# Turning a layer norm's rows on VectorE and through DRAM instead of on TensorE

## What was changed

The first layer norm's rows no longer go through TensorE. They go in four blocks c of 512 columns:

- VectorE transposes block c in squares behind the split of slot `LN_BLOCKED[c]` = 11, 12, 12, 13 into a buffer of its own (`ln_blocks`).
- SP saves it (`save_ln`) and fetches it (`fetch_ln`); these stand between the loads 15 to 19.
- ScalarE copies block c to `act_hi` in slot `LN_SPLIT[c]` = 15, 16, 16, 17, and VectorE subtracts for `act_lo` in the same slot.
- TensorE waits for block j before piece 16 + j of `c_q`, not for the whole before the first.

The rest is renumbering: the identity's load counts on `const_in`, five semaphores are used for two purposes (`land_in`), counts of `turned_l` and `rows_blocked` shift, and the 20 matmuls at the kernel's start go to four banks instead of one.

```diff
-LN_SLOT = 11
+LN_BLOCKED = (11, 12, 12, 13)
+LN_SPLIT = (15, 16, 16, 17)
...
+    ln_scratch = nc.dram_tensor("ln_scratch", (4, TT * QUADS, P, P), F32, kind="Internal").ap()
...
+    ln_blocks = [at(f"ln_blocks{i}", kb, [TT * QUADS, P]) for i, kb in enumerate((148, 152, 136, 140))]
+    ln_land = at("ln_land", 164, [4, 4 * T])
...
-            sp.dma_start(ident[:], identity).then_inc(ident_in, 16)
+            sp.dma_start(ident[:], identity).then_inc(const_in, 16)
...
-            loads(12, 20)
+            def save_ln(c):
+
+                sp.wait_ge(rows_blocked, c + 1)
+                sp.dma_start(ln_scratch[c].rearrange("m p e -> p m e"), ln_blocks[c][:]).then_inc(ln_out[c % 2], 16)
+
+            def fetch_ln(c):
+
+                sp.wait_ge(ln_out[c % 2], 16 * (c // 2 + 1))
+                for m in range(QUADS):
+                    src = ln_scratch[c, TT * m:TT * m + TT].rearrange("t (i a) e -> a (t i) e", i=QUADS)
+                    sp.dma_start(ln_land[SQ * m:SQ * m + SQ, c].rearrange("p (s e) -> p s e", e=P), src)\
+                        .then_inc(land_in[c], 16)
+
+            loads(12, 16)
+            save_ln(0)
+            loads(16, 17)
+            save_ln(1)
+            fetch_ln(0)
+            save_ln(2)
+            loads(17, 18)
+            fetch_ln(1)
+            save_ln(3)
+            fetch_ln(2)
+            loads(18, 19)
+            fetch_ln(3)
+            loads(19, 20)
             sp.wait_ge(h_done, 8)
...
+                for c in range(4):
+                    if n == LN_SPLIT[c]:
+                        act.wait_ge(land_in[c], 16 * QUADS)
+                        act.activation(squared(act_hi[:, 4 * c:4 * c + 4, :]), slices(ln_land[:, c]), ACT.Copy)\
+                           .then_inc(turned_h, 1)
...
-                if LN_SLOT < n <= LN_SLOT + 4:
-                    for b in (2 * (n - 1 - LN_SLOT), 2 * (n - 1 - LN_SLOT) + 1):
-                        turned_part(b, 0)
...
+                for c in range(4):
+                    if n == LN_BLOCKED[c]:
+                        dve.wait_ge(h_done, 4 + c + 1)
+                        for t in range(TT):
+                            squares(ln_blocks[c][:], t, h_tok[:, t, c * 512:(c + 1) * 512], rows_blocked)
+                    if n == LN_SPLIT[c]:
+                        dve.wait_ge(turned_h, c + 1)
+                        part = (slice(None), slice(4 * c, 4 * c + 4))
+                        dve.tensor_tensor(squared(act_lo[part]), slices(ln_land[:, c]),
+                                          squared(act_hi[part].bitcast(F32)), ALU.subtract).then_inc(turned_l, 1)
...
-                if LN_SLOT < n <= LN_SLOT + 4:
-                    for b in (2 * (n - 1 - LN_SLOT), 2 * (n - 1 - LN_SLOT) + 1):
-                        lo_of_turned(b, 0)
...
-                if LN_SLOT <= n < LN_SLOT + 4:
-                    for b in (2 * (n - LN_SLOT), 2 * (n - LN_SLOT) + 1):
-                        turn(b, h_tok, 0, h_done)
...
-                pe.matmul(side[3][:, 0:P], ones[:], ones[:], start=True, stop=True)
+                pe.matmul(side[j // 4 % 4][:, j % 4 * P:(j % 4 + 1) * P], ones[:], ones[:], start=True, stop=True)
...
-            pe.wait_ge(turned_l, 8)
-            t_phase("c_q", 4, 4, act_hi, act_lo)
+            pe.wait_ge(const_in, 16 * 8)
+            for j in range(4):
+                n = FIRST["c_q"] + j
+                pe.wait_ge(turned_l, j + 1)
+                t_piece(Nth(n), GROUP["c_q"], j, 4, act_hi, act_lo)
+                after(n)
```

More of the change, by code:

```diff
@@ L331, in encoder_program @@
         root_ready = sem("root_ready")
+        ln_out = [sem(f"ln_out{i}") for i in range(2)]
         h_done = sem("h_done")
@@ L393, in encoder_program @@
         ff_out = sem("ff_out")
-        ff_in = [sem(f"ff_in{i}") for i in range(5)]
+        land_in = [sem(f"land_in{i}") for i in range(5)]
         part_in = [sem(f"part_in{i}") for i in range(8)]
@@ L618, in save_c @@
             def save_c(j):
-                sp.wait_ge(rows_blocked, j + 1)
+                sp.wait_ge(rows_blocked, 4 + j + 1)
                 save(j, c_blocks[:, j], rows_out)
@@ L996, in root, with turned_part @@
                 act.activation(r, r, ACT.Sqrt).then_inc(root_ready, 1)
-            def turned_part(b, k0):
-                act.wait_ge(turned, k0 + b + 1)
+            def turned_part(b):
+                act.wait_ge(turned, b + 1)
                 t, k = b // 4, 4 * (b % 4)
@@ L1063, in slot @@
                     if i:
-                        act.wait_ge(rows_blocked, 2 + i)
+                        act.wait_ge(rows_blocked, 6 + i)
                     if i == F_ROWS:
@@ L1222, in _ @@
             for b in (0, 1, 2):
-                turned_part(b, 8)
+                turned_part(b)
             root(3)
-            turned_part(3, 8)
+            turned_part(3)
             load_table(ACT.Silu)
             for b in (4, 5, 6, 7):
-                turned_part(b, 8)
+                turned_part(b)
             def round_ff(c):
                 i = c if c < 2 else 2 + (c - 2) % 3
-                act.wait_ge(ff_in[i], 16 * QUADS * (1 if c < 2 else (c - 2) // 3 + 1))
+                act.wait_ge(land_in[i], 16 * QUADS * ((1 if c < 2 else (c - 2) // 3 + 1) + (i < 4)))
                 if c < 6:
@@ L1763, in _ @@
             norm_part(0, 1, z, ln1_rows, h_done)
-            lo_of_turned(0, 8)
+            lo_of_turned(0)
             norm_part(0, 2, z, ln1_rows, h_done)
-            lo_of_turned(1, 8)
+            lo_of_turned(1)
             norm_part(0, 3, z, ln1_rows, h_done)
-            lo_of_turned(2, 8)
+            lo_of_turned(2)
             dve.wait_ge(piece_used, n + 16)
             last_residual(g0 + 3, 3)
-            lo_of_turned(3, 8)
+            lo_of_turned(3)
             invert_root(3)
@@ L1784, in _ @@
             act_total(0)
-            lo_of_turned(4, 8)
+            lo_of_turned(4)
             norm_part(1, 2, z, ln1_rows, h_done)
-            lo_of_turned(5, 8)
+            lo_of_turned(5)
             norm_part(1, 3, z, ln1_rows, h_done)
-            lo_of_turned(6, 8)
-            lo_of_turned(7, 8)
+            lo_of_turned(6)
+            lo_of_turned(7)
             def lo_of_ff(c):
@@ L2140, in four_blocks, with turn @@
                 mm.then_inc(piece_used, 1)
-            def turn(b, src, k0, rows):
+            def turn(b):
                 t, k = b // 4, 4 * (b % 4)
-                if b == 0 and not k0:
-                    pe.wait_ge(ident_in, 16)
-                pe.wait_ge(rows, k0 + b + 1)
+                pe.wait_ge(h_done, 8 + b + 1)
                 if b >= 4:
-                    pe.wait_ge(turned_l, k0 + b - 3)
+                    pe.wait_ge(turned_l, 4 + b - 3)
                 for j in range(4):
-                    mm = pe.transpose(turn_bank(b)[:, j * P:(j + 1) * P], src[:, t, (k + j) * P:(k + j + 1) * P],
+                    mm = pe.transpose(turn_bank(b)[:, j * P:(j + 1) * P], z[:, t, (k + j) * P:(k + j + 1) * P],
                                       ident[:])
@@ L2314, in turn_first_tile @@
                 if q:
-                    turn(q - 1, z, 8, h_done)
+                    turn(q - 1)
             begin_group(GROUP["w_o"] + 3)
@@ L2329, in _ @@
                     if (t, q) in turn_after:
-                        turn(turn_after[t, q], z, 8, h_done)
+                        turn(turn_after[t, q])
             for j in range(4, 8):
```

17 lines of the change are left out of this document (8 added, 9 removed).

## The program it belongs to

```python
h = _layernorm(x, ln_emb_g, ln_emb_b)
for l in range(DEPTH):                       # DEPTH = 1
    proj = h @ w_in[l]
    (q_hg, i_hg, f_fw, f_bw, g_hg, c_q, c_kv, k_rope, q_mem, gates) = _split(proj, IN_SPLITS)
    ...
    y_mla = _mla_branch(c_q, c_kv, k_rope, cos, sin, ...)
    y_mem = _memory_branch(q_mem, mem, mem_w_kv[l])
    ...
    h = _layernorm(ALPHA * h + mix, ln1_g[l], ln1_b[l])
    ff = (jax.nn.silu(h @ w_ffn_gate[l]) * (h @ w_ffn_up[l])) @ w_ffn_down[l]
    h = _layernorm(ALPHA * h + ff, ln2_g[l], ln2_b[l])
```

## Baseline

| What | us |
|---|---|
| median of 3 runs | 1716.46 |
| lowest, highest | 1715.71, 1716.59 |
| the profiled execution, its own time | 1715.36 |
| its span in the trace | 1713.6 |

### Profiler output for the unedited kernel

One profiled execution on the slowest core, in us unless ns is written; L12 is line 12 of the kernel. 1 busy time (PEld: TensorE's weight loads), 2 busy tenths in 40 slices (PEclk: granted clock), 3 DMA queues, 4 the chain that ended last, 5 costly groups with the idle time before them and its releaser, 6 DMA issues.

```text
span 1713.6 us, 20425 instructions
## 1 busy us (share of the span) xinstructions
PE 1706.1 (100%) x8742; PEld 1416.2 (83%) x8742; DVE 1157.7 (68%) x996; ACT 812.5 (47%) x669; POOL 94.7 (6%) x87
## 2 busy tenths in 40 slices
PE   9999999999999999999999999999999999999999
PEld 8888888888878788888888888888888888888886
DVE  4764556677675746444666679888879798655445
ACT  4454555455444535444444526554555545443332
POOL 0000002213021300000000000000000000000000
PEclk9999999999999999999999999999999999999999
DMA  9666875555455567646888958778787876878553
GB/s 364 239 248 214 257 236 202 173 187 171 163 177 178 173 197 260 243 172 221 270 268 261 381 172 266 240 248 251 231 260 238 245 243 164 267 244 307 196 197 123
DMA packets 140250, 391.69 MB, mean 229 GB/s; under 512 B 9088, under 2 KB 60672, under 8 KB 125696
## 3 DMA queue, kind: packets, MB, share of 16 engines
q1 hardware_dynamic: 132448, 370.86, 64.5%
q0 software_dynamic: 2720, 10.49, 3.4%
q10 hardware_dynamic: 4992, 9.05, 1.4%
HBM read 361.91 MB, written 27.79 MB: 227 GB/s over the span
## 4 chain that ended last, share of the span: by engine, by line
PE 98%; DVE 1%; DMA 0%; issue 0%; ACT 0%; POOL 0%; DVEq 0%; POOLq 0%
PE pair L2089 21%; PE pair L2091 21%; PE pair L2090 21%; PE pair L2363 4%; PE pair L2364 4%; PE pair L2365 4%; PE pair L2063 3%; PE side L2343 3%; PE side L2344 3%; PE side L2345 3%; PE pair L2061 1%; PE pair L2343 1%; PE pair L2345 1%; PE pair L2344 1%; PE pair L2073 1%; PE side L2171 1%
## 5 line engine op out<-in xcount | busy, mean ns | idle before, releaser
L1348 DVE TENSOR_TENSOR weight_lo<-raw,weight_hi 128x2048 fp32r<-128x2048 f32 x210 | 482.1, 2298 | 417.8 <-ACT weight_hi L940 416.4
L940 ACT ACTIVATE weight_hi<-raw 128x2048 fp32r<-128x2048 f32 x210 | 402.4, 1916 | 535.5 <-DMA raw<-in_stream 535.2
L2089 PE MATMUL pair<-weight_hi,act_both 128*128 128x512 f32 x928 | 369.3, 398 | 0.6 <-DVE weight_lo L1348 0.6
L2091 PE MATMUL pair<-weight_hi,act_both 128*128 128x512 f32 x928 | 361.7, 390 | 0.0
L2090 PE MATMUL pair<-weight_lo,act_both 128*128 128x512 f32 x928 | 361.4, 389 | 0.0
L2089 PEld LDWEIGHTS pair<-weight_hi,act_both 128*128 128x128 f32 x928 | 174.2, 188 | 36.9 <-issue 1.3
L2091 PEld LDWEIGHTS pair<-weight_hi,act_both 128*128 128x128 f32 x928 | 174.2, 188 | 36.6
L2090 PEld LDWEIGHTS pair<-weight_lo,act_both 128*128 128x128 f32 x928 | 174.4, 188 | 35.6 <-issue 0.2
L1247 ACT ACTIVATE part_hi<-part_raw 128x2048 fp32r<-128x2048 f32 x60 | 113.8, 1912 | 117.0 <-DVE part_raw L1831 48.5
L1811 DVE TENSOR_TENSOR part_lo<-part_raw,part_hi 128x2048 fp32r<-128x2048 f32 x60 | 136.6, 2283 | 38.6 <-ACT part_hi L1247 38.6
L2089 PE MATMUL pair<-weight_hi,ff_both 128*128 128x512 f32 x352 | 136.9, 389 | 0.0
(11 more groups left out here) (316 smaller groups left out, 2545.1 us busy)
## 6 DMA issues: line engine op xcount, KB each, us to landing
raw<-in_stream SPq DMA_DIRECT2D x256, 1024.0 KB, 5.4
part_raw<-in_stream SPq DMA_DIRECT2D x30, 1024.0 KB, 7.0
part_raw<-in_stream POOLq DMA_DIRECT2D x10, 1024.0 KB, 10.3
scratch<-spill ACTq DMA_DIRECT2D x32, 256.0 KB, 5.1
ln_rows<-in_ln_rows SPq DMA_DIRECT2D x6, 1024.0 KB, 8.0
gate<-scratch SPq DMA_DIRECT2D x12, 512.0 KB, 6.7
ff_scratch<-ff_blocks SPq DMA_DIRECT2D x11, 512.0 KB, 5.3
ff_land<-ff_scratch SPq DMA_DIRECT2D x44, 128.0 KB, 5.3
```

Of the source, the lines that this page charges most:

```text
L940: act.activation(hi_of(n), raw_of(n), ACT.Copy).then_inc(extra_h if extra(n) else h_ready, 1)
L1348: dve.tensor_tensor(lo_of(n), raw_of(n), hi_of(n).bitcast(F32), ALU.subtract)\
L2089: pe.matmul(out, hi[:, k0 + k, tok], w_hi[:, k, :], start=first and k == 0, stop=False)
L2091: mm = pe.matmul(out, lo[:, k0 + k, tok], w_hi[:, k, :], start=False, stop=last and k == 3)
```

## Forecast, written ahead of the run

TensorE (PE) was taken as the bound, busy 1706.1 of 1713.6 us. Waits of 6.9 and 2.9 us ahead of pieces 16 and 17, less 3.6 saved, gave +6.1 and a median of 1722.6 us; range 1718.0 to 1727.0.

## Timing with the edit

Run time went up by 0.59%.

| | before | after |
|---|---|---|
| median, us | 1716.53 (4 runs, 1715.71 to 1716.66) | 1727.61 (4 runs, 1724.6 to 1729.04) |
| the profiled execution, us | 1715.36 | 1727.44 |
| its span, us | 1713.6 | 1725.7 |

The change makes the kernel slower: ratio 1.0059, interval 1.0047 to 1.0072. The medians lie 11.1 us apart and the two spans 12.1; I had forecast +6.1. The direction and the place were right, and the size was not: the measured median lies 0.6 us above the upper end of my range, 1727.0 (by the ratio, 1716.46 x 1.0059 = 1726.6, it would lie just inside).

A forecast was written before the change was run, and what follows sets the result against it.

The forecast's parts named there:

- The gain of 3.6 us: On PE, dropping the 32 transposes lets piece 16 start at 97.99 instead of 101.62: 3.63 us, the whole gain.
- the part on SP: SyncE issues in order, so loads behind waiting saves and fetches go late: load 17 by 4.8 us, load 18 by 6.4.
- The 4.16 us from landing to split: ScalarE and VectorE, slot 15: from load landing through both weight splits, 4.16 us; with subtraction and 0.1 to PE, 5.5.
- The queue in one line: DMA queue taken as serving transfers in order: load 17 streamed by 99.0, landed 99.4; load 18 landed 107.7.
- The clock: TensorE's clock in the wait before piece 16: a fall was taken at 0, with 2.6 us kept for the range.
- the rival at +8.7: TensorE's clock falls to half in the wait ahead of piece 16: +8.7 us, 1725.2 us, chance 0.12.
- The loads are not held up by the queue: Saves and fetches stream beside the loads, only SP's issue order costs: +2.4 us, 1718.9 us, chance 0.12.
- Part is given back: Later waits of 2.0 and 0.6 us on VectorE shrink as PE comes late: +3.5 us, 1720.0 us, chance 0.05.
- The change does what it is for: Nothing is exposed at c_q, block 0 arriving by 97.99: the 3.6 us are gained, 1712.9 us, chance 0.05.

The follow-up runs named there:

- loads first: The changed kernel with only SP's order altered, each load ahead of the save or fetch it stood behind: ratio 1.0025 to the kernel before, 1720.26 us.
- quarter of the bytes: The changed kernel with each save and fetch carrying a quarter of its block, same order: ratio 1.0021 to the kernel before.
- filled wait: The changed kernel with 40 matmuls of ones between pieces 15 and 16, so TensorE does not stand idle: ratio 1.0063 to the kernel before.
- code fetch moved: The changed kernel with 96 more instructions, long fulfilled waits, on PE in pieces 3 to 10, shifting its code fetches: ratio 1.005 to the kernel before.
- new banks: The kernel before with only the change's opening matmuls, in four banks in place of one: ratio 0.9999.
- both orders: The changed kernel with loads ahead of saves and fetches on SP, and blocks split ahead of weights in slots 15 to 17: ratio 1.0027 to the kernel before.
- block before piece: The changed kernel with blocks split ahead of the weights in slots 15 to 17, SP's order kept: ratio 1.0042 to the kernel before.
- angles later: The changed kernel with loads spread among saves and fetches, blocks split first in slots 15 to 18, h_tok rows behind load 23, angles in slot 21: ratio 1.0014.

## Review

### Why the prediction was right in direction and short in size

**The gain of 3.6 us** is there: with the loads first PE is ready for piece 16 at 98.0 (100.51 less the wait of 2.5), forecast 97.99.

**The mechanism** is the one forecast. Loads 17 and 18 stand behind saves and fetches in SP's list (taking them out gave back 5.8 us, 0.34% of 1716); block 0 stands behind the split of piece 17 (undoing that alone let piece 16 start at 100.20); the bytes count (a quarter of them gave back 6.5 us). These shares overlap and are not to be added.

**The step that failed is the issue of load 18**, in the part on SP, with what it does to landings:

| | forecast | measured |
|---|---|---|
| PE ready for piece 16 | 97.99 | 99.44 |
| load 17 issued, landed | 92.1, 99.4 | 93.54, 104.13 |
| piece 16 starts, after a wait of | 104.9, 6.9 | 109.63, 10.2 |
| load 18 issued, landed | 99.1, 107.7 | 105.45, 112.71 |
| piece 17 starts, after a wait of | 113.2, 2.9 | 118.17, 1.4 |
| piece 20 starts | 129.5 | 134.66 |

The 4.16 us from landing to split, the subtraction and the 5.44 us a piece held, so the miss at piece 20, 5.2 us, is the landing of load 18, 5.0 us late, and 0.17 in piece 17. Load 18 took 7.3 us, less than the 8.6 that I had given it; it was issued 6.3 us late. 1.4 of that was there already when load 17 went (1.0 from the opening). The other 4.9 arose between the two issues, 11.9 us apart where I had 7.0. Of these, 3.4 are the issuing of fetch 2: I had taken the 2.2 us of the earlier trace rows, and behind the full queue it took 5.61. The other 1.5 are save 2, on whose landing that fetch waits: my queue has it through at 96.5 and so landed at about 96.9, and it landed at 99.78. The slow issues of load 17 and fetch 1 (1.70 and 3.28 us) cost little by themselves: SP had done them and save 3 at 99.07, and stood 0.7 us more for save 2. That the slow issuing hangs on what is in the queue is shown by the quarter of the bytes; what holds SP up there stays open.

**Load 17** landed 4.7 us late, 1.4 of it from its issue. The queue in one line was a good sum for its bulk (99.0 forecast, 100.5 measured, with the issue 1.4 late); the other 3.3 us are the straggling packets. They make the first wait 10.2 and not 6.9. They are not in the sum, since piece 17 hangs on load 18. That the second wait came out 1.5 us below the forecast is the half clock in piece 16, which ran 1.54 us longer: with the wait filled, where both loads landed some 2 us earlier (101.97 and 110.92), the second wait is 2.9.

**The clock** fell, as the rule of the Trainium skill cited in the prediction says (TensorE: Matmul & The Clock Gate, Part 1); the trace now agrees, with a granted clock of 0.50, the level of 1.2 GHz, in piece 16 after the wait of 10.2 us. It cost nothing in the changed kernel, because the second wait hid it, as argued. So the rival at +8.7 came out near the time by another way: its price of 2.6 us is not in the sum. Where a fall stood ahead of no further wait, it did cost 1.7 to 1.9 us (loads first, filled wait, quarter of the bytes, code fetch moved).

**The other rivals.** *The loads are not held up by the queue*: refuted by the quarter of the bytes. *Part is given back*: true in kind, 0.6 us at the attention's wait and not the 2.6 that it needed. *The change does what it is for*: only with half of the data.

**What I had at nothing and was not**: the wait of 1.3 us on `rope_x`, 1.36 at the end. A weight load issued at 347.48 took 6.2 us there, with one code packet in its flight, in the DMA view from 347.4 to 354 us:

```profile
q8 instruction: 1, 0.02, 0.9%
...
raw<-in_stream SPq DMA_DIRECT2D x1, 1024.0 KB, 6.2
```

The other profiles bear it out. In the eight kernels with a code packet inside this load's flight the load took 5.4 to 6.2 us and PE waited 0.5 to 1.4 on `rope_x`; in the other four (before, new banks, filled wait, code fetch moved) no packet started in its flight, it took 4.8 or 4.9, and there is no wait. Instructions added to PE or taken from it shift the places where its code is fetched. That the packet causes this wait is inferred from these twelve profiles; it was not tried alone.

**The sum**: 6.1, + 5.0 for load 18, + 0.2 in piece 17, + 1.4 on `rope_x`, − 0.6 given back = 12.1, the difference of the spans.

### What to carry to other kernels

In a queue that issues in order, price a moved transfer by what is issued behind it, and not at the durations of an empty queue: behind the full queue here the issuing engine itself stood (5.61 us for a fetch that took 2.2), and every later load was late by that too. Put loads that are due ahead of transfers that must wait for data, and see that the engines behind them don't split late data in the order of arrival of something later still. If the added bytes don't fit between two loads, send only the part that does: half of the change kept most of its half of the gain in its profile, while the whole of it cost 11 us. What a second queue for the saves and fetches would do, issued by another engine, was not measured.

### What the runs showed of the hardware that was not expected

- **A packet of code can hold up a load of data.** With one 16 KB packet of the instruction queue in its flight a load of 1 MB took 10.6, 8.8 and 8.8 us, without it 7.7, among the same saves and fetches (three profiles with it, one without). The Trainium skill (Runtime: NRT & Kernel Launch, Instruction fetch mechanics) says that an engine fetches its code in 16 KiB blocks over a DMA queue of its own and that the cost is mostly hidden. The size agrees; none of the waits of PE listed here is put down to code, but the load beside it came late.
- **SP can stand without a semaphore.** Inside the fetch of block 2 it stood 4.2 us, 3.1 in each of the two kernels where load 17 took 8.8 us, and 2.6 with the code elsewhere, each time until 0.2 to 0.3 us before load 17 landed; with a quarter of the bytes it did not stand. That the queue of the slowest DMA engine was full is my reading; no view shows a queue's filling.
- **The half clock did not need a wait of 10 us.** It came in piece 16 with a wait of 2.7 us (both orders), inside piece 17 after one of 2.8 (loads first), and inside piece 18 after three of 0.9, 1.9 and 2.0 (block before piece); it did not come in piece 16 after 2.5 (loads first), nor after the single 2.0 us of the earlier trace rows, nor after 1.6, 0.9 and 1.2 (angles later). Each time it took 1.4 to 2.7 us of a piece, its matmuls 0.43 us apart instead of 0.23.
